# GpSimd makes one of the twelve weight-half remainders of an expert pair, on a semaphore of its own

### What does this kernel compute?

```python
def swiglu(h, wg, wu, wd):
    return (jax.nn.silu(h @ wg) * (h @ wu)) @ wd      # 1024 x 3584, 1024 x 3584, 3584 x 1024

def expert_block(args):
    idx, e = args
    xb = t[idx]
    return swiglu(xb, w_gate[e], w_up[e], w_down[e])
yb = lax.map(expert_block, (tok_p.reshape(n_blocks, MOE_BLOCK), blk_e))
y = jnp.zeros((T, D), jnp.float32).at[tok_p].add(yb.reshape(P, D).astype(jnp.float32) * g_p[:, None])
```

### What does the change do?

For the B positions from the fifth position on (25 of them, first round only) the remainder of half h+3 is made by GpSimd, with the same subtraction of a 128x2048 half, and signalled on `cut_lo_pool`. VectorE leaves these halves out. Whoever waits for a remainder (TensorE before its matmuls, the load queue before it reuses a raw buffer) waits on the semaphore and count that belong to that half.

```diff
+def bisect(numbers, n):
+    return sum(m <= n for m in numbers)
+POOL_H = [gate_h(0, i) + 3 for i in range(LEAD, N_SEQ) if SEQ[i][0] == "B"]
...
+        def low_done(h):
+            n = bisect(POOL_H, h)
+            if h in POOL_H:
+                return cut_lo_pool, n
+            return cut_lo, h + 1 - n
...
-                    sp.wait_ge(cut_lo, last_here + 1)
+                    sp.wait_ge(*low_done(last_here))
...
+            for h in POOL_H:
+                ring = h % CUT_SLOTS
+                pool.wait_ge(cut_hi, h + 1)
+                nc.gpsimd.tensor_tensor(w_lo[:, ring, :, :], raw_at(h)[0], w_hi[:, ring, :, :].bitcast(F32),
+                                        ALU.subtract).then_inc(cut_lo_pool, 1)
...
-                    if h + n < gate_h(r + 1, 0):
+                    if h + n < gate_h(r + 1, 0) and h + n not in POOL_H:
                         cut(h + n)
...
-                    pe.wait_ge(cut_lo, h + half + 1)
+                    pe.wait_ge(*low_done(h + half))
```

More of the change, by code:

```diff
@@ L258, in build_encoder @@
         cut_lo = sem("cut_lo")
+        cut_lo_pool = sem("cut_lo_pool")
         w_used = sem("w_used")
```

### Where does the old version spend its time?

How to read it: one execution, slowest core, us unless ns; L and a number is a source line. 1 busy time by engine, 2 the same in 40 slices (tenths; PEclk the granted TensorE clock), 3 DMA queues, 4 the chain that set the end, 5 groups by cost and what they waited for, 6 DMA issues and landing times.

```text
span 1469.6 us, 17827 instructions
## 1 busy us (share of the span) xinstructions
PE 1387.4 (94%) x6909; PEld 1143.3 (78%) x6909; DVE 1173.5 (80%) x1055; ACT 980.9 (67%) x992; POOL 44.7 (3%) x53
## 2 busy tenths in 40 slices
PE   8999999999997979999999999999999999999984
PEld 7857888887795768877888787888877788887773
DVE  6476555555667678999898999999899999898995
ACT  6465543344536466877777888777778787778873
POOL 1140000000002110000000000000000000000000
PEclk9999999999999989999999999999999999999997
DMA  7604555544450739999999999999999999999990
GB/s 263 208 1 158 208 193 180 193 172 172 157 201 1 258 100 341 388 388 393 393 380 395 371 392 395 394 382 394 363 395 393 393 390 393 367 396 395 393 353 31
DMA packets 184048, 431.09 MB, mean 293 GB/s; under 512 B 6780, under 2 KB 9892, under 8 KB 183956
## 3 DMA queue, kind: packets, MB, share of 16 engines
q1 hardware_dynamic: 182996, 426.82, 78.5%
q0 software_dynamic: 960, 3.05, 0.7%
HBM read 428.53 MB, written 1.05 MB: 292 GB/s over the span
## 4 chain that ended last, share of the span: by engine, by line
PE 54%; DVE 36%; issue 5%; ACT 4%; DMA 0%; SPq 0%; DVEq 0%; ACTq 0%
DVE w_lo L1049 27%; PE bank L1732 15%; PE bank L1734 15%; PE bank L1733 15%; ACT w_hi L610 2%; PE bank L2157 2%; PE bank L1873 1%; DVE arena L1612 1%; PE bank L2111 1%; PE bank L1838 1%; PE bank L2112 1%; PE bank L2091 1%; DVE at_lo L1601 1%; DVE at_hi L1605 1%; DVE per_group L1200 1%
## 5 line engine op out<-in xcount | busy, mean ns | idle before, releaser
L1049 DVE TENSOR_TENSOR w_lo<-raw,w_hi 128x2048 fp32r<-128x2048 f32 (+2 forms) x238 | 530.9, 2268 | 59.4 <-ACT w_hi L610 59.4
L610 ACT ACTIVATE w_hi<-raw 128x2048 fp32r<-128x2048 f32 (+2 forms) x238 | 445.1, 1901 | 134.0 <-PE bank L1734 123.2
L1049 DVE TENSOR_TENSOR w_lo<-arena,w_hi 128x2048 fp32r<-128x2048 f32 x168 | 377.4, 2286 | 30.2 <-ACT w_hi L610 30.1
L610 ACT ACTIVATE w_hi<-arena 128x2048 fp32r<-128x2048 f32 x168 | 316.8, 1915 | 57.0 <-PE bank L1734 48.4
L1732 PE MATMUL bank<-w_hi,act_hi 128*128 128x512 f32 (+1 forms) x792 | 308.9, 390 | 6.7 <-DVE act_lo L1165 4.1
L1734 PE MATMUL bank<-w_hi,act_lo 128*128 128x512 f32 (+1 forms) x792 | 305.3, 386 | 0.0
L1733 PE MATMUL bank<-w_lo,act_hi 128*128 128x512 f32 (+1 forms) x792 | 305.1, 385 | 0.0
L1732 PEld LDWEIGHTS bank<-w_hi,act_hi 128*128 128x128 f32 x792 | 149.6, 189 | 38.2 <-DVE act_lo L1165 5.0
L2111 PE MATMUL bank<-w_hi,act_hi 128*128 128x512 f32 x448 | 176.4, 394 | 0.2
L2112 PE MATMUL bank<-w_lo,act_hi 128*128 128x512 f32 x448 | 174.7, 390 | 0.0
L1734 PEld LDWEIGHTS bank<-w_hi,act_lo 128*128 128x128 f32 x792 | 149.5, 189 | 30.3
(11 more groups left out here) (243 smaller groups left out, 1467.2 us busy)
## 6 DMA issues: line engine op xcount, KB each, us to landing
arena<-in_moe_w_down_dram SPq DMA_DIRECT2D x58, 1024.0 KB, 10.0
raw<-in_moe_w_gate_dram SPq DMA_DIRECT2D x57, 1024.0 KB, 9.3
raw<-in_moe_w_up_dram SPq DMA_DIRECT2D x57, 1024.0 KB, 9.3
arena<-in_moe_w_gate_dram SPq DMA_DIRECT2D x55, 1024.0 KB, 9.2
arena<-in_moe_w_up_dram SPq DMA_DIRECT2D x55, 1024.0 KB, 9.4
raw<-in_moe_w_down_dram SPq DMA_DIRECT2D x54, 1024.0 KB, 9.6
raw<-in_ffn_w_gate_dram SPq DMA_DIRECT2D x14, 1024.0 KB, 5.4
raw<-in_ffn_w_up_dram SPq DMA_DIRECT2D x14, 1024.0 KB, 5.2
```

Of the source, the lines that this page charges most:

```text
L610: nc.scalar.activation(w_hi[:, ring, :, 0:width], src[:, :, 0:width], ACT.Copy).then_inc(cut_hi, 1)
L1049: nc.vector.tensor_tensor(w_lo[:, ring, :, 0:width], raw_at(h)[0][:, :, 0:width], w_hi[:, ring, :, 0:width].bitcast(F32), ALU.subtract).th ...
```

### How fast was the old version?

| | |
|---|---|
| median of 3 runs | 1474.99 us (1474.28 to 1475.89) |
| profiled execution: its own time | 1471.7 us |
| profiled execution: span | 1469.6 us |
| TensorE busy in the span | 94% |
| VectorE busy | 80% |
| ScalarE busy | 67% |
| GpSimd busy | 3% |
| stretch 1000 to 1100 us: TensorE, VectorE, ScalarE, GpSimd busy | 97.94, 92.61, 78.03, 0.00 us |
| stretch 1000 to 1100 us: granted clock, DMA | 1.00, 382 GB/s |
| the cuts `w_lo`, L1049, in `raw` and `arena` forms | 530.9 us in 238 and 377.4 us in 168 instructions |

### What did the forecast say?

It took TensorE and VectorE, nearly level and tied in a loop, as the bound. 25 positions times 2.4 us is 60 us, minus 5 us hidden by row gathers: 1475 + 55 = 1530 us, range 1504 to 1552.

### Faster or slower?

The kernel now needs 3.8% more time.

The kernel after takes 1530.99 us (median of 5 runs, 1528.13 to 1538.67) against 1474.28 us before; the ratio is 1.0382, 95% interval 1.0357 to 1.0407. The profiled execution took 1538.67 us, its span is 1536.9 us, and the mean granted clock is 0.965, against 0.988 before.

A forecast was written before the change was run, and what follows sets the result against it.

The forecast's parts named there:

- A delay of the small product reaches TensorE whole.: Expert stage: TensorE already waits for x2_lo by up to 1.1 us, so any delay of the small product reaches it undiminished.
- GpSimd does not run beside VectorE.: GpSimd's subtraction and VectorE's two-SBUF-input work exclude each other; a 0.17 us VectorE instruction had lasted 2.12 us.
- 4.65 us for 2048 elements.: GpSimd's remainder of h+3: 2.354 us per 1024 elements a partition, so about 4.65 us for 2048.
- 2.4 us a position, 60 us.: VectorE's cut of h+4 starts at 1062.9, not 1060.5; small product 2.4 us later, 60 us over 25 positions.
- TensorE needs h+3 itself later than that.: TensorE needs the remainder of h+3 only after GpSimd finishes it, so that remainder adds nothing to the delay.
- Three positions hide most of it, minus 5 us.: In three positions TensorE gathers rows between gate and up, hiding most of the delay: minus 5 us.
- The way to the other side, 1455 us: GpSimd overlaps VectorE freely, x2_lo comes 2.25 us earlier, waits of about 0.8 us vanish: 1455 us; faster given 5%.

### Why was the prediction right in its sum and not in all its steps?

The terms first: the expert stage goes through positions of six weight halves. In each of 25 of them VectorE used to cut (make the remainder of) half h+3, then cut h+4, then compute the small product, and a little later x2_lo, the remainder for which TensorE waits before its down matmuls; GpSimd now makes the remainder of h+3.

The main cause of the measured 56.7 us is that GpSimd's subtraction, 4.6 us alone, shuts out VectorE's cut of the next half: that cut lasted 4.6 us in place of 2.28, so the small product, x2_lo and TensorE's down matmuls came 1.8 to 2.2 us later in each of 22 positions, and somewhat more where the clock fell; in the other three TensorE had other work to hide most of it. The stage in which this happens grew by 57.0 us, from 893.0 to 950.0.

- **"A delay of the small product reaches TensorE whole."** Right. From position to position x2_lo falls back against the kernel before by 2.20 or 2.21 us in six of the eight positions without a gather of rows or a drop of the clock. In the other two it is 1.76 and 1.77 us, where VectorE had idled 0.42 us for h+4 before the change. And TensorE's weight loads wait 34.0 us for it in 500 us, where they had waited 10.7.
- **"GpSimd does not run beside VectorE."** Right, and shown. With a GpSimd subtraction of the same size added to the kernel before, and nobody waiting for it, the kernel took 1547.45 us in place of 1475.55, with single cuts of up to 5.45 us; with memsets of 4.70 us in its place, which only write SBUF, it took 1476.06 us. The Trainium skill, page SBUF — State Buffer, section "Who interferes with whom", says that a VectorE instruction with two SBUF inputs contends with a GpSimd instruction that reads SBUF and not with one that only writes it; both halves of that agree with these runs, by cuts of up to 5446 ns beside GpSimd's subtractions and at most 2295 ns beside its memsets.
- **"4.65 us for 2048 elements."** Right: 4.59 us where it did not have to wait. The Trainium skill, page GPSIMD Engine Reference, section "Elementwise — side-by-side cycle accounting", gives 4497 ns for a float32 add of 2048 elements, and the trace is close to it.
- **"2.4 us a position, 60 us."** A little too large; it left out an overlap. GpSimd begins while VectorE's cut of h+2 ends, and the cut behind it finishes 2.15 us after GpSimd's end, not 2.28. Measured are 2.2 us, or 1.8 where VectorE had idled.
- **"TensorE needs h+3 itself later than that."** Right. No wait of TensorE for a remainder by GpSimd shows.
- **"Three positions hide most of it, minus 5 us."** Right. In the positions in which TensorE gathers rows between gate and up, two of three show 0.14 and 0.15 us, the third 1.22 us, behind a drop of the clock.
- **The clock was not in the sum.** Behind 16 of the 23 waits of TensorE of 1.9 to 2.7 us the granted clock fell to its lower level, 1.2 GHz, for up to 3.4 us. A position behind such a stretch lost 2.27 to 2.94 us, one without it at most 2.21. The excess over 2.21, added up over the profiled run, is 6 us (8 us if the positions where VectorE had idled are counted from 1.77), and about 1 us in a gather position. That is an estimate from the trace; no run isolates it. The kernel with half the remainder on GpSimd, with waits of at most 2.1 us, had no such stretch between 560 and 1430 us and still lost 19.3 us, so the loss does not hang on the clock alone. The step that was too large and the one left out nearly cancel: that 1530 us met 1530.99 so closely is luck.
- **The way to the other side, 1455 us, did not exist.** It supposed that a VectorE freed of the cut would bring x2_lo 2.25 us earlier. With the cut left out altogether, and GpSimd idle, the kernel took 1477.10 us, the same as before. In the position that the prediction read, VectorE's cut of h+4 had run back to back with that of h+3, which looked like an engine behind its work, but ScalarE had delivered h+4 at 1060.31, only 0.15 us before VectorE was free for it at 1060.46 (the start of the two cuts, 1058.26, and 2.2 us). ScalarE's lead was at most 0.16 us in 22 of the 25 positions and 0.55 us in three. The error was in taking 92% busy and a gapless row for a limit, without asking when the next input arrived.

So the change had nothing to win, and put 2.2 us of standing still into a loop in which TensorE, ScalarE and VectorE are level.

### What carries over to other kernels?

Before an operation goes to GpSimd, look at what VectorE does meanwhile: if it is elementwise work on two SBUF tensors and GpSimd reads SBUF, their times add, as in these runs, and GpSimd's time is the longer one. Before relieving an engine, look at when the input of its next instruction is there; the difference (here at most 0.16 us in 22 of 25 positions) and not the length of the instruction taken away (2.28 us) bounds the gain. To find out, leave the work out in one run: it costs little and shows what such a change can win at most.

### What did the runs show of the hardware that was not expected?

- Where VectorE's cuts followed each other without a gap, VectorE went first: with the added subtraction GpSimd waited for one cut of VectorE in most positions (recorded 5.7 to 6.0 us) and for two that followed without a gap in six of 25 (recorded 8.5 us), and worked about 3.45 us of either. In the kernel after GpSimd got in because VectorE's next cut waited for ScalarE.
- VectorE's instructions with one input in PSUM ran on beside GpSimd's subtraction: 0.41 and 0.74 us, against 0.42 and 0.74 us before.
- The profile counts the wait of a shut-out engine as its busy time: VectorE's busy time was 1173.5 us before and 1173.0 after, with 25 cuts fewer.
- GpSimd's subtraction of a tensor from itself held VectorE for 3.45 us, that of two tensors of the same size for about 4.5 us (1097.65 to 1102.12). Why was not tried.
